# Attention order on VectorE and ScalarE, one reciprocal moved from GpSimd, and one early load, in a two-layer decoder trunk

## The diff under test

In attention, the reciprocal of pair 1's sums is now computed on VectorE (`inverse`), and GpSimd only scales. In VectorE's list, `split_mix(23)` stands behind the reciprocal and `heads_out(0)`, `operands(3, KN)` behind `maxima(2)`, the first rows of `gate_a(0)` ahead of `maxima(3)`, and `split_mix(25)` is done in two halves, one ahead of `scale(3)` and one behind `heads_out(2)`. In ScalarE's list `probs(1)` stands ahead of `split_mix(24)` and `split_mix(25)` behind `operands(3, VV)`. At the very start, the second chunk's second half of up weights is loaded into `gates[:, 0, :]`, not yet in use, instead of slot 0 of the ring; that load no longer waits for the first products (`whole_done`). Both splits of those weights read from there, and in the first chunk ScalarE does this split between the two row blocks of `silu`.

```diff
             def load_up(L, f, q, r, j, a, room=None):
-                dst = raw[:, r, :].rearrange("p (k u n) -> p k u n", k=4, u=2)
+                dst = (raw[:, r, :] if room is None else room).rearrange("p (k u n) -> p k u n", k=4, u=2)
...
                 load_up(L, f, q0, 2, 1, 0)
-                if L == 0 and f == 0:
-                    sp.wait_ge(whole_done, 1)
-                load_up(L, f, q0 + 1, 0, 1, 1)
+                load_up(L, f, q0 + 1, 0, 1, 1, early_room if L == 0 and f == 0 else None)
...
             def normalise(L, p):
                 row, st = scores[:, p % 2, :], stat2[:, p % 2, :]
-                pool.wait_ge(exp_done.sem, exp_done.upto(L, p + 1))
-                pool.tensor_tensor(st[:, 12:16], st[:, 8:12], neg_one[:, :], ALU.pow).then_inc(inv_done.sem, 1)
                 pool.wait_ge(inv_done.sem, inv_done.upto(L, p + 1))
...
             def ffn(L, f):
-                silu(L, f, 0)
-                split(L, q0 + 1, 0, None, u0 + 2)
+                if f == 0 and L == 0:
+
+                    act.wait_ge(rstd_done.sem, rstd_done.upto(0, TB))
+                    silu_rows(0, 0, 0, 0)
+                    split(0, 1, 0, None, 2, early_room)
+                    silu_rows(0, 0, 0, 1)
+                else:
+                    silu(L, f, 0)
+                    split(L, q0 + 1, 0, None, u0 + 2)
...
                 operands(L, 3, (KN,))
+                probs(L, 1)
                 split_mix(L, 24)
-                probs(L, 1)
                 operands(L, 3, (QRO,))
-                split_mix(L, 25)
                 softmax(L, 2)
                 heads_out(L, 1)
                 operands(L, 3, (VV,))
+                split_mix(L, 25)
                 probs(L, 2)
...
+            def inverse(L, p):
+                st = stat2[:, p % 2, :]
+                dve.wait_ge(exp_done.sem, exp_done.upto(L, p + 1))
+                dve.reciprocal(st[:, 12:16], st[:, 8:12]).then_inc(inv_done.sem, 1)
+
...
                 split_mix(L, 22)
+                operands(L, 2, (QRO,))
+                inverse(L, 1)
+                heads_out(L, 0)
                 split_mix(L, 23)
-                operands(L, 2, (QRO,))
-                heads_out(L, 0)
-                operands(L, 3, (QN, KN))
+                operands(L, 3, (QN,))
                 rope_cosine(L, 3)
                 probs(L, 1)
                 maxima(L, 2)
-                operands(L, 3, (QRO,))
+                operands(L, 3, (KN, QRO))
                 scale(L, 2)
                 heads_out(L, 1)
                 split_mix(L, 24)
                 operands(L, 3, (VV,))
                 probs(L, 2)
+                dve.wait_ge(gate_sig.sem, gate_sig.upto(L, 4 * TB))
+                gate_a(L, 0, 0)
                 maxima(L, 3)
-                dve.wait_ge(gate_sig.sem, gate_sig.upto(L, 4 * TB))
-                gate_a(L, 0)
+                gate_a(L, 0, 1)
+                half_split(L, (MIX0 + M_AP) // RING, M_AP % RING, 0)
                 scale(L, 3)
                 heads_out(L, 2)
-                split_mix(L, 25)
+                half_split(L, (MIX0 + M_AP) // RING, M_AP % RING, 1)
                 split_mix(L, 26)
                 probs(L, 3)
-                gate_a(L, 1)
+                gate_a(L, 1, 0)
+                gate_a(L, 1, 1)
...
                 if f == 0 and L == 0:
-                    split(L, q0 + 1, 0)
+                    split(0, 1, 0, None, early_room)
                     addB_first(L, f, 0)
```

More of the change, by code:

```diff
@@ L222, in trunk @@
         stat2 = sb("stat2", [P, 2, 16])
-        half_neg, neg_one = sb("half_neg", [P, 2]), sb("neg_one", [P, 4])
+        half_neg = sb("half_neg", [P, 2])
         table_junk = sb("table_junk", [P, 1])
@@ L230, in trunk @@
         window_f = gates[:, 1, 2 * S:8 * S]
+        early_room = gates[:, 0, :]
         first_gain = gain[0:KD, 0:P]
@@ L243, in trunk @@
         warm_set, gain_turned, gain_kept = sem("warm_set"), sem("gain_turned"), sem("gain_kept")
-        whole_done = sem("whole_done")
         first_sq, first_part = sem("first_sq"), sem("first_part")
@@ L464, in load, with load_up @@
                 sp.dma_start(dst, src).then_inc(raw_landed[r], 16)
-            def load_up(L, f, q, r, j, a):
+            def load_up(L, f, q, r, j, a, room=None):
                 src = ups[f][L, a * 4 * P:(a + 1) * 4 * P, :].rearrange("(k p) (u n) -> p k u n", p=P, u=2)
-                dst = raw[:, r, :].rearrange("p (k u n) -> p k u n", k=4, u=2)
+                dst = (raw[:, r, :] if room is None else room).rearrange("p (k u n) -> p k u n", k=4, u=2)
                 load(L, q, r, src[:, :, 0, bass.ds(j * CH, CH)], dst[:, :, 0, :])
@@ L532, in _ @@
             pool.memset(causal[:, 0:P], 0.0).then_inc(seen_set, 1)
-            pool.memset(neg_one[:, :], -1.0).then_inc(exponent_set, 1)
             def load_tables():
@@ L631, in next_gain @@
                 broadcast(gain[:, :], gains[bass.ds(L * 3 + s + 1, 1), :], gain_landed)
-            pool.wait_ge(exponent_set, 2)
+            pool.wait_ge(exponent_set, 1)
             def rest(L):
@@ L685, in _, with split @@
         def _(act):
-            def split(L, q, r, m=None, twos=0):
+            def split(L, q, r, m=None, twos=0, room=None):
                 per_layer = GROUPS // RING + 2 * UPS[r]
@@ L693, in split @@
                 for dst, src in split_pieces(m):
-                    last = act.activation(dst(w_hi[:, r, :]), src(raw[:, r, :]), ACT.Copy)
+                    last = act.activation(dst(w_hi[:, r, :]), src(raw[:, r, :] if room is None else room), ACT.Copy)
                 last.then_inc(w_hi_done.sem, 1)
@@ L1073, in minus, with split @@
                 return dve.tensor_tensor(dst, a, b, ALU.subtract)
-            def split(L, q, r, m=None):
+            def split(L, q, r, m=None, room=None):
                 dve.wait_ge(w_hi_done.sem, w_hi_done.upto(L, RING * q + r + 1))
                 for dst, src in split_pieces(m):
-                    last = minus(dst(w_lo[:, r, :]), src(raw[:, r, :]), dst(w_hi[:, r, :].bitcast(F32)))
+                    last = minus(dst(w_lo[:, r, :]), src(raw[:, r, :] if room is None else room),
+                                 dst(w_hi[:, r, :].bitcast(F32)))
                 last.then_inc(w_lo_done.sem, 1)
@@ L1505, in rope_cosine @@
                 times(rope_rows(p)[0], psum[:, 2 + QRO, 0:S], rot_f[:, 0, :]).then_inc(rope_cos.sem, 1)
+            def inverse(L, p):
+                st = stat2[:, p % 2, :]
+                dve.wait_ge(exp_done.sem, exp_done.upto(L, p + 1))
+                dve.reciprocal(st[:, 12:16], st[:, 8:12]).then_inc(inv_done.sem, 1)
             def scale(L, p):
                 row, st = scores[:, p % 2, :], stat2[:, p % 2, :]
-                dve.wait_ge(exp_done.sem, exp_done.upto(L, p + 1))
-                dve.reciprocal(st[:, 12:16], st[:, 8:12]).then_inc(inv_done.sem, 1)
+                inverse(L, p)
                 dve.wait_ge(inv_done.sem, inv_done.upto(L, p + 1))
@@ L1535, in heads_out, with gate_a @@
                 low(L, o_hi, p + 1, flat(o, 1), psum[:, 0, :], flat(o, 0), o_lo)
[L1537 to L1541, removed]
+            def gate_a(L, n, t):
+                g = gates[:, t, n * N512:(n + 1) * N512]
+                products(dve, L, a_done, n, t, MIX0 + M_PP + n)
+                times(g, g, psum[:, 2 + 2 * n + t, :]).then_inc(a_gated.sem, 1)
             def gate_b(L, n, t):
@@ L1750, in whole_products @@
                             turn_first(t, 1)
-                        last = nc.tensor.matmul(psum[:, bank[t], :], first_x(0, t)[:, k, :],
+                        nc.tensor.matmul(psum[:, bank[t], :], first_x(0, t)[:, k, :],
                                                 raw[:, 0, k * N512:(k + 1) * N512], start=(k == 0), stop=False)
-                last.then_inc(whole_done, 1)
                 nc.tensor.sem_inc(w_used.sem, 1)
```

## The program it belongs to

```python
for l in range(DEPTH):
    x = x + 0.5 * swiglu_ffn(rms_norm(x, norm_ffn1[l]), ffn1_up[l], ffn1_down[l])
    h = rms_norm(x, norm_mix[l])
    proj = h @ w_in[l]
    x_pool, q_lat, kv_lat, k_rope, gate_logits = jnp.split(proj, SPLIT_POINTS, axis=-1)
    gates = sigmoid(gate_logits + b_gate[l])                   # two branches of 1024
    branch_a = causal_multiscale_pool(x_pool, ...) @ w_pool_proj[l]
    branch_b = mla_attention(q_lat, kv_lat, k_rope, ...) @ w_attn_proj[l]
    x = x + (gates[0] * branch_a + gates[1] * branch_b) @ w_out[l]
    x = x + 0.5 * swiglu_ffn(rms_norm(x, norm_ffn2[l]), ffn2_up[l], ffn2_down[l])
return rms_norm(x, final_norm)

# in mla_attention, for each block of 128 queries:
s = (q_nope @ k_nope + q_rope @ k_rope) * scale
s = where(causal mask, s, lowest)
p = softmax(s, axis=-1)
o = p @ v
```

## Where the time went without the edit

| | us |
|---|---|
| median of three runs | 1094.61 (1094.57 to 1095.54) |
| the profiled execution | 1093.98 |
| its span | 1092.2 |
| TensorE matmul busy | 1081.2 (99%) |
| VectorE busy | 888.8 (81%) |
| ScalarE busy | 650.2 (60%) |
| GpSimd busy | 82.4 (8%) |

### Profiler output for the unedited kernel

How to read it: one execution, slowest core, us unless ns; L and a number is a source line. 1 busy time by engine, 2 the same in 40 slices (tenths; PEclk the granted TensorE clock), 3 DMA queues, 4 the chain that set the end, 5 groups by cost and what they waited for, 6 DMA issues and landing times.

```text
span 1092.2 us, 15427 instructions
## 1 busy us (share of the span) xinstructions
PE 1081.2 (99%) x5309; PEld 906.2 (83%) x5309; DVE 888.8 (81%) x1159; ACT 650.2 (60%) x828; POOL 82.4 (8%) x107
## 2 busy tenths in 40 slices
PE   9999999999999999999999999999999999999997
PEld 6788888988988888888888888888899888888886
DVE  5989988766887698988889988976678777988895
ACT  5656654656953565665565755646478446565563
POOL 0038000100300000000000000001012000000001
PEclk9999999999999999999999999999999999999999
DMA  8576584754545555555646567738444555656651
GB/s 280 187 233 223 200 270 167 251 163 129 192 125 187 175 192 193 196 188 192 213 147 217 180 204 264 241 120 281 129 143 155 193 171 157 220 166 198 221 173 60
DMA packets 140235, 207.44 MB, mean 190 GB/s; under 512 B 5224, under 2 KB 103728, under 8 KB 139680
## 3 DMA queue, kind: packets, MB, share of 16 engines
q1 hardware_dynamic: 137472, 196.89, 55.0%
q0 software_dynamic: 2144, 9.12, 2.3%
q10 hardware_dynamic: 576, 0.85, 0.2%
HBM read 205.66 MB, written 1.05 MB: 189 GB/s over the span
## 4 chain that ended last, share of the span: by engine, by line
PE 91%; ACT 4%; DVE 1%; POOL 1%; issue 1%; DMA 0%; POOLq 0%; SPq 0%; DVEq 0%; ACTq 0%
PE psum L1669 29%; PE psum L1671 29%; PE psum L1670 29%; PE psum L1760 2%; PE psum L1687 1%; ACT w_hi L694 1%; ACT xs L875 1%; PE psum L1751 1%; DVE w_lo L1073 1%; ACT scores L887 1%; DMA raw<-ffn_up_dram 0%; POOL stat L605 0%; DVE oT L1073 0%; PE psum L1948 0%; POOL scores L609 0%
## 5 line engine op out<-in xcount | busy, mean ns | idle before, releaser
L1073 DVE TENSOR_TENSOR w_lo<-raw,w_hi 128x2048 fp32r<-128x2048 f32 (+6 forms) x278 | 413.7, 1513 | 77.4 <-ACT w_hi L694 76.7
L1669 PE MATMUL psum<-w_hi,xT 128*128 128x512 f32 (+2 forms) x984 | 383.1, 389 | 0.4 <-DVE w_lo L1073 0.4
L1671 PE MATMUL psum<-w_hi,xT 128*128 128x512 f32 (+2 forms) x984 | 379.3, 385 | 0.0
L1670 PE MATMUL psum<-w_lo,xT 128*128 128x512 f32 (+2 forms) x984 | 378.9, 385 | 0.0
L694 ACT ACTIVATE w_hi<-raw 128x2048 fp32r<-128x2048 f32 (+4 forms) x168 | 286.4, 1711 | 72.3 <-PE psum L1671 66.9
L1669 PEld LDWEIGHTS psum<-w_hi,xT 128*128 128x128 f32 x984 | 184.8, 188 | 40.2 <-DVE w_lo L1073 1.9
L1671 PEld LDWEIGHTS psum<-w_hi,xT 128*128 128x128 f32 x984 | 184.7, 188 | 37.1
L1670 PEld LDWEIGHTS psum<-w_lo,xT 128*128 128x128 f32 x984 | 184.9, 188 | 34.5 <-issue 0.2
L811 ACT ACTIVATE oT<-xs 128x1024 fp32r<-128x1024 f32 x72 | 76.5, 1062 | 69.0 <-DVE xs L1073 69.0
L779 ACT ACTIVATE scores<-psum,stat 128x256 f32<-128x256 f32 x88 | 41.2, 473 | 114.0 <-PE psum L1671 113.1
L1073 DVE TENSOR_TENSOR oT<-xs,oT 128x1024 fp32r<-128x1024 f32 x72 | 88.1, 1227 | 0.0
(11 more groups left out here) (216 smaller groups left out, 1410.3 us busy)
## 6 DMA issues: line engine op xcount, KB each, us to landing
raw<-ffn_up_dram SPq DMA_DIRECT2D x172, 512.0 KB, 4.9
raw<-ffn_down_dram SPq DMA_DIRECT2D x44, 1024.0 KB, 4.8
raw<-w_in_dram SPq DMA_DIRECT2D x20, 1024.0 KB, 5.4
raw<-w_attn_proj_dram SPq DMA_DIRECT2D x8, 1024.0 KB, 5.1
raw<-w_out_dram SPq DMA_DIRECT2D x8, 1024.0 KB, 5.2
raw<-w_uq_dram SPq DMA_DIRECT2D x8, 576.0 KB, 4.1
gates<-b_gate_dram POOLq DMA_DIRECT2D x4, 1024.0 KB, 7.8
raw<-w_ukv_dram SPq DMA_DIRECT2D x8, 512.0 KB, 3.8
```

What stands on the lines that cost most here:

```text
L1073: return dve.tensor_tensor(dst, a, b, ALU.subtract)
L1669: nc.tensor.matmul(dst, a_hi, b_hi, start=first, stop=False)
L1670: nc.tensor.matmul(dst, a_hi, b_lo, start=False, stop=False)
L1671: return nc.tensor.matmul(dst, a_lo, b_hi, start=False, stop=last)
```

## A guess before measuring

TensorE was taken to set the time, busy 1081.2 of 1092.2 us. 2 x 1.2 us in attention plus 0.4 at the start, about 2.8, less new small waits, gave 2.6: 1092.0 us, range 1091.1 to 1093.8.

## Measured

The edit hardly moved the run time (-0.34%).

| | before | after |
|---|---|---|
| median, us (7 runs each) | 1094.61 (1093.79 to 1097.66) | 1090.54 (1090.42 to 1091.79) |
| ratio, 95% interval | | 0.9966 (0.9956 to 0.9975) |
| the profiled execution | 1093.98 | 1090.48 |
| its span | 1092.2 | 1088.7 |
| TensorE matmul busy | 1081.2 | 1079.7 |

The account below looks back on a forecast made before the run.

Parts of the forecast that it names:

- about 1.2 us a layer in attention: Attention, each layer: scaling gap, slower first transposes and later split's wait go; counted 1.1 to 1.3 us, summed as 1.2.
- 0.4 us at the start: Kernel start: up weights asked for earlier, down weights land perhaps 1 us earlier, one 0.43 us wait goes; summed as 0.4.
- 0.2 us taken off for new small waits: Whole kernel: some new small waits bring the summed gain from about 2.8 us to 2.6.
- only TensorE's gaps can be won: Whole kernel: TensorE sets the time, busy 1081.2 of 1092.2 us, so only its own gaps can be won.
- both attention gaps: Attention, both layers: TensorE's 0.8 us wait for GpSimd's scaling of the second pair's scores goes.
- the subtraction moved behind the reciprocal is still in time for its user: Attention, VectorE: the delayed 2048-column subtraction ends near 298.3, is needed at about 301, and costs nothing.
- the later split's wait: Attention: halving the later split and moving it ahead takes away a wait of some 0.2 us.
- the wait near 37.5 us: Kernel start: TensorE's one wait there, 0.43 us at 37.5, should go with the earlier weights.
- The early megabyte: Kernel start, slower case: it shares DMA engines with first weights, delaying TensorE 3 us or more; 1096 us, slower 0.04.
- slower first transposes: Attention, second pair: first transposes took 0.88 us against 0.66 in the next pair; the excess goes with the gap.
- the power for slow on GpSimd: Attention: GpSimd's power begins at 294.26 and takes 2.37 us for four columns before it scales.
- the reciprocal for fast on VectorE: Attention: VectorE's same-size reciprocal took 0.18 us; done at about 294.4, it lets GpSimd end near 296.3.

## Review

### Why the prediction was right in direction and 1.5 us too small

**The main cause.** In each of the two layers TensorE stood idle before transposing the second pair's scaled scores, because GpSimd's inversion of their sums ran into a 2048-column subtraction on VectorE: 2.37 us for a power that takes 1.05 us when nothing meets it. With the reciprocal on VectorE and that subtraction moved behind it, and nothing else changed, the kernel took 1092.31 us against 1094.57: 2.26 of the 4.07 us. In its trace that alone brings TensorE's work 1.03 and 1.02 us forward in the two layers. The step of the forecast that failed was the size of its terms: about 1.2 us a layer in attention measured 1.47, 0.4 us at the start measured 0.63, and 0.2 us taken off for new small waits measured nothing that the change brought.

**What held.** The forecast said that only TensorE's gaps can be won, that both attention gaps would close, that the subtraction moved behind the reciprocal is still in time for its user, that the later split's wait would go, and that the wait near 37.5 us would go with the early load. The traces bear out all five, and everything behind moved up with TensorE. The early megabyte did not delay the start: TensorE took up the first weights at 6.71 us, and the early load was issued at 9.16.

**The terms that were mis-sized.** First, "1.1 to 1.3 us in each layer" for attention measured 1.47. Its first part, the gap ahead of the second pair's transposes, came out: 0.82 and 0.22 make 1.04, against 1.03 measured. One of these two pieces carried a wrong name. Beside the listed wait of 0.82 us stood 0.22 us for "slower first transposes (0.88 us against 0.66 in the next pair)". The 0.66 is a row of the chain that ended last, which leaves out what lies under the matmul ahead; the timeline has 0.82 for the same six transposes (kernel before, first the chain, then the timeline):

```profile
308.41 0.66 PE psum L1962 x6
```

```profile
308.25 0.82 PE L1962 MATMUL psum<-ident,scores 128*128 128x128 f32 x6
```

So the transposes were slower by 0.06 us only, and the other 0.16 us was gap hidden under the drawn end of the matmul ahead (drawn 0.28 us long, where the next normally starts after 0.12). That the sum fitted was luck: what was left out of one row made up for what was hidden in the other.

The second part, the low half of the first attention projection's weights, was put at "some 0.2 us", from a listed wait of 0.17 us, and measured 0.44. Here the hidden part was not counted: the profile draws the matmuls with modelled ends that reach beyond the start of the next. TensorE's timeline before and then after, around the first attention projection:

```profile
318.05 0.82 PE L1962 MATMUL psum<-ident,scores 128*128 128x128 f32 x6
319.04 0.50 PE L1669 MATMUL psum<-w_hi,oT 128*128 128x512 f32 x1 [0.17 <-DVE w_lo L1073]
```

```profile
316.48 0.82 PE L1971 MATMUL psum<-ident,scores 128*128 128x128 f32 x6
317.05 0.47 PE L1679 MATMUL psum<-w_hi,oT 128*128 128x512 f32 x1
```

From the start of the transposes to the next matmul it is 0.99 us before and 0.57 after: the gap was 0.42 us, of which 0.25 lay under the drawn end of the transposes. Two matmuls further on the difference is 0.45 us. Such hidden gaps count as busy, so they also have a share in the 1.5 us by which TensorE's busy time fell with the same matmuls. It cost the forecast about 0.5 us over both layers. What closed this gap is seen on VectorE, before and then after:

```profile
316.70 4.48 DVE L1073 TENSOR_TENSOR w_lo<-raw,w_hi 128x2048 fp32r<-128x2048 f32 x2
```

```profile
311.92 1.22 DVE L1075 TENSOR_TENSOR w_lo<-raw,w_hi 128x1024 fp32r<-128x1024 f32 x1
...
315.12 3.42 DVE L1075 TENSOR_TENSOR w_lo<-raw,w_hi 128x1024 fp32r<-128x1024 f32 x2
```

Before, the whole 2048-column subtraction stood behind the last pair's scaling and ended at 318.98, just ahead of TensorE's 319.04. After, one half of it is done by 313.14 and the other, the first of the two in the last row, by 316.34, 0.7 us ahead of TensorE. No run takes this apart from the rest of the reordering.

Second, the start, put at 0.4 us, measured 0.63 us in the trace (0.62 with the early load alone), for the same reason: the listed wait was 0.43, but that matmul started 0.84 us after the one ahead of it (36.70 to 37.54), where 0.23 us is the usual distance. The early load alone took the median from 1094.47 to 1093.67 us, a ratio of 0.9992 with an interval (0.9983 to 1.0001) that just reaches no change.

Third, "less some new small waits" took 0.2 us off. The one new wait in the trace, 0.16 us listed at 91.8 us in a later chunk of the first block, also came in a kernel that had nothing of the change but the moved reciprocal and subtraction, so nothing shows that the change brought it.

**What is left.** Attention 2.93 and the start 0.63 make 3.56 us; the two profiled executions differ by 3.5. From the median before, 1094.61 us, that alone gives about 1091.1, the very edge of the range. The medians differ by 4.07 (2.7 to 4.8 by the interval of the ratio). The last 0.5 us is not assigned: the kernel before was profiled at 1093.98 us, 0.6 under its median and with its first weights landing earlier than in any other trace, so it lies within the spread between executions, which no term of the sum had.

**The mechanism, where the forecast was right for half a reason.** The forecast took the power for slow on GpSimd (2.37 us) and the reciprocal for fast on VectorE (0.18 us). With the reciprocal moved and the order left, the time was 1094.85 us against 1094.47. With the whole change but the power still on GpSimd, it was 1094.24 against 1094.47: the subtraction met the scaling, which took 3.66 us instead of 1.61, so that TensorE's transposes came 1.8 us later in each layer than in the kernel after, and the rest of the gain was lost on that. With the power on GpSimd and the subtraction two places further back it was 1090.96 against 1094.57, as good as the change. So either engine can invert, once the large subtraction is out of the way: it must neither stand ahead of the reciprocal in VectorE's list nor begin ahead of a GpSimd instruction of that chain and run beside it. The forecast moved the subtraction for VectorE's queue alone and gained the free road for GpSimd unasked.

The Trainium skill, "SBUF — State Buffer", section "Who interferes with whom", states that a VectorE instruction with two SBUF inputs contends with a GpSimd instruction that reads SBUF, and calls the lock on what they share exclusive. The traces agree: the subtraction reads its weights and their high half from SBUF, and a GpSimd instruction that began inside it ended only after it, by 0.14 us or so less than its own time (power 0.89 us after, of 1.05; second scaling 0.47, of 0.61; rotary product 0.60, of 0.73; rotary sum 0.60, of 0.74). The other way round, GpSimd instructions already running kept their time, and the subtraction grew by the overlap less some 0.13 us (0.30 us for 0.43, 0.42 for 0.56). One thing fits less well: two small 64-row subtractions behind it, also with two SBUF inputs, kept their usual 0.85 us together while the power was still drawn as running; no run here separates that. The runs show the overlap and its price, not the ports themselves. The same section says that a VectorE instruction with at most one SBUF input does not contend, outside certain modes: here the heads' subtraction, one input in PSUM, ran from 294.77 to 295.46 under the scaling, which kept its 1.61 us.

### What to carry to other kernels

Price a TensorE gap by the distance between matmul starts against the same distance where nothing waits, not by the listed wait: 0.17 us listed was 0.42 us of gap. Compare rows of one view only: the chain leaves out overlaps that the timeline draws. When a short GpSimd instruction on a critical chain looks slow, see what VectorE runs beside it before moving it to another engine: with the power left on GpSimd, one subtraction two places further back in VectorE's list was worth 3.3 us (1094.24 to 1090.96). Where two parts need each other, each tried alone may show nothing: the reciprocal moved without the order left the time at 1094.85 against 1094.47. A total near zero can also hide a loss: the whole change without the reciprocal came to 1094.24, and in it TensorE's transposes had lost 0.77 us in each layer against the kernel before, which other gains made up.

### What the runs showed of the hardware that was not expected

- GpSimd instructions beside VectorE's 2048-column subtraction: power 2.37 us against 1.05, both scalings together 3.66 against 1.61 (the second alone 2.66 against 0.61), rotary product 1.70 against 0.73, rotary sum 2.60 against 0.74.
- In the pairs of these rows, whichever began first kept its time. VectorE pays too where it comes second: that subtraction took 2.58 and 2.70 us where GpSimd was already at work when it began, with overlaps of 0.43 and 0.56 us, against 2.28 or 2.29 for nearly all others of its size.
- The landing of the first weights moved TensorE's early matmuls by up to 1.0 us between the profiled executions of kernels that do the same up to there.
